# Third weights of the last four experts in two halves, and eight constant products ahead of the last second weights

## The diff under test

The third weights of experts 28 to 31 become eight pieces of 512 KB instead of four of 1 MB: first columns 0 to 511 of the four, then columns 512 to 1023. `pe_last` waits for the halves separately and reports each half as used after its own products. The expert pieces become 100, with the same bytes. The last eight take turns 92 to 99 of the 23 homes: extra0, extra1, T8, T8b, wr3, wr4, and the two `raw` tiles that pieces hz0 and hz1 use next; the 96 before ended at T8b. Eight products of a constant 128 x 128 tile with itself are put at the start of `pe_last`.

```diff
     for g in range(8):
         for name in ("gate", "up", "down"):
-            for e in range(4 * g, 4 * g + 4):
-                add("e_" + name, I["w_exp_" + name][0, e], slice(None))
+            for cut in (slice(0, 512), slice(512, 1024)) if (g, name) == (7, "down") else (slice(None),):
+                for e in range(4 * g, 4 * g + 4):
+                    add("e_" + name, I["w_exp_" + name][0, e], cut)
...
+    half = {(e, f): place["e_down"][4 * f + e] for f in range(2) for e in range(28, 32)}
...
     def pe_last(pe, w):
 
+        constant_products(pe, psum[3][:, 0:128], 8)
         for e in range(28, 32):
             w.wait_ge(*at_("loaded", expert["up", e]))
...
-        for e in range(28, 32):
-            w.wait_ge(*at_("loaded", expert["down", e]))
         for f in range(2):
+            for e in range(28, 32):
+                w.wait_ge(*at_("loaded", half[e, f]))
             for k in range(2):
                 for e in range(4):
                     o = 32 * e
-                    i = expert["down", 28 + e]
-                    t = pe.matmul(dps[f][o:o + 32, :], aT[:, k, o:o + 32], plain_of(i)[:, k, 512 * f:512 * f + 512], start=k == 0, stop=k == 1)
-                    if f == k == 1:
+                    i = half[28 + e, f]
+                    t = pe.matmul(dps[f][o:o + 32, :], aT[:, k, o:o + 32], plain_of(i)[:, k, :], start=k == 0, stop=k == 1)
+                    if k == 1:
                         t.then_inc(*did("w_used", "used", i))
-                    elif k == 1 and e == 3:
-                        t.then_inc(*did("last_pe", "last", "down"))
...
# ScalarE copies columns 0 to 511 of the result, VectorE the others:
-        w.wait_ge(*at_("last", "down"))
+        w.wait_ge(*at_("used", half[31, 0]))
...
-        w.wait_ge(*at_("used", expert["down", 31]))
+        w.wait_ge(*at_("used", half[31, 1]))
```

More of the change, by code:

```diff
@@ L301, in build @@
     moe0, moe1 = first["e_gate"], first["hz"]
-    expert = {(n, e): i for n in ("gate", "up", "down") for e, i in enumerate(place["e_" + n])}
+    expert = {(n, e): i for n in ("gate", "up", "down") for e, i in enumerate(place["e_" + n]) if e < 28 or n != "down"}
+    half = {(e, f): place["e_down"][4 * f + e] for f in range(2) for e in range(28, 32)}
     ffn = {(n, c): i for n in ("gate", "up", "down") for c, i in enumerate(place["f_" + n])}
@@ L1196, in down @@
         def down(e):
-            i = expert["down", e]
-            x = plain_of(i)
-            w.wait_ge(*at_("loaded", i))
+            ii = [expert["down", e]] if e < 28 else [half[e, f] for f in range(2)]
+            for i in ii:
+                w.wait_ge(*at_("loaded", i))
             w.wait_ge(*at_("dense", "scaled", e))
@@ L1202, in down @@
                 ps = yb[d // 2][0][:, 256 * (d % 2):256 * (d % 2) + 256]
+                x, o = (plain_of(ii[0]), 128 * d) if e < 28 else (plain_of(ii[d // 4]), 128 * (d % 4))
                 for k in range(2):
-                    t = pe.matmul(ps, x[:, k, 128 * d:128 * d + 128], dhs[e % 4][:, k, :], start=e == k == 0 and d % 2 == 0,
+                    t = pe.matmul(ps, x[:, k, o:o + 128], dhs[e % 4][:, k, :], start=e == k == 0 and d % 2 == 0,
                                   stop=False, skip_group_check=True)
             if e < 28:
-                t.then_inc(*did("w_used", "used", i))
+                t.then_inc(*did("w_used", "used", ii[0]))
             elif e == 31:
```

## The program it belongs to

```python
def hierarchical_moe(h, ...):
    ...                                  # router: combine (t, 32), two non-zero entries a token
    hg = jnp.einsum('td,edf->tef', t, w_gate)       # first weights,  1024 x 256 an expert
    hu = jnp.einsum('td,edf->tef', t, w_up)         # second weights, 1024 x 256
    act = jax.nn.silu(hg) * hu * combine[:, :, None]
    y = jnp.einsum('tef,efd->td', act, w_down)      # third weights,  256 x 1024
    return y.reshape(b, s, d)

# h = h + hierarchical_moe(rms_norm(h, norm_moe), ...);  x = rms_norm(h, norm_final)
# second block: proj = rmsnorm(x, attn_pre_norm) @ w_in_2; hz, hq, sq, ... are 512-column cuts of it
```

## Where the time went without the edit

| what | before |
|---|---|
| device time, median of 3 | 1048.92 us |
| span of the profiled execution | 1050.0 us |
| TensorE busy | 994.2 us (95%) |
| transfers from 560 to 678 us | 415 to 423 GB/s, 16 engines at a share of about 1.0 |
| transfers from 678 to 685 us | 228 GB/s, share 0.64 |
| granted clock, 656 to 660 / 664 to 668 us | 1.00 / 0.50 |
| granted clock, 620 to 624 / 624 to 628 us | 1.00 / 0.59 |
| TensorE busy from 710 to 760 and from 900 to 1000 us | 50.00 of 50.00 and 100.00 of 100.00 us |

### One profiled run, no edit

One profiled execution on the slowest core, in us unless ns is written; L12 is line 12 of the kernel. 1 busy time (PEld: TensorE's weight loads), 2 busy tenths in 40 slices (PEclk: granted clock), 3 DMA queues, 4 the chain that ended last, 5 costly groups with the idle time before them and its releaser, 6 DMA issues.

```text
span 1050.0 us, 19418 instructions
## 1 busy us (share of the span) xinstructions
PE 994.2 (95%) x8568; PEld 919.7 (88%) x8568; DVE 626.8 (60%) x833; ACT 514.3 (49%) x693; POOL 19.7 (2%) x23
## 2 busy tenths in 40 slices
PE   7999999999999999999996587799999999999998
PEld 6999999899989999997673455499999999999998
DVE  6798789868766875443110110189985755555566
ACT  5576497844675563523110111277666653443453
POOL 0000021001000000000000000000000000000000
PEclk9999999999999999999998988899999999999999
DMA  7665453446245357888999999954323356555531
GB/s 290 246 236 192 170 201 124 168 156 236 81 150 212 139 224 297 315 354 333 420 420 420 421 419 423 394 192 177 139 81 128 119 206 205 196 181 189 193 121 41
DMA packets 34871, 241.74 MB, mean 230 GB/s; under 512 B 4064, under 2 KB 4448, under 8 KB 6368
## 3 DMA queue, kind: packets, MB, share of 16 engines
q1 hardware_dynamic: 33264, 233.32, 58.3%
q0 software_dynamic: 1232, 6.99, 1.9%
q10 hardware_dynamic: 288, 0.15, 0.1%
HBM read 239.36 MB, written 1.08 MB: 229 GB/s over the span
## 4 chain that ended last, share of the span: by engine, by line
PE 76%; DMA 12%; DVE 7%; ACT 2%; SPq 2%; issue 1%; DVEq 0%; ACTq 0%
PE ps L479 18%; PE ps L481 18%; PE ps L480 18%; DMA wr<-in_c_weights 8%; PE ps L568 3%; PE ps L1278 3%; DMA T8b<-in_c_weights 3%; SPq L3053 2%; DVE wlo L2044 2%; PE ps L965 1%; PE ps L1228 1%; DVE xs L2276 1%; ACT whi L1388 1%; PE ps L1305 1%; PE ps L830 1%
## 5 line engine op out<-in xcount | busy, mean ns | idle before, releaser
L2044 DVE TENSOR_TENSOR wlo<-raw,whi 128x2048 fp32r<-128x2048 f32 (+1 forms) x119 | 271.2, 2282 | 113.7 <-ACT whi L1388 113.3
L479 PE MATMUL ps<-XUh,whi 128*128 128x256 f32 x992 | 280.4, 283 | 0.7 <-DVE wlo L2044 0.6
L480 PE MATMUL ps<-XUl,whi 128*128 128x256 f32 x992 | 276.2, 278 | 0.0
L481 PE MATMUL ps<-XUh,wlo 128*128 128x256 f32 x992 | 276.2, 278 | 0.0
L1388 ACT ACTIVATE whi<-raw 128x2048 fp32r<-128x2048 f32 (+1 forms) x119 | 225.0, 1893 | 47.7 <-PE ps L481 41.2
L479 PEld LDWEIGHTS ps<-XUh,whi 128*128 128x128 f32 x992 | 186.5, 188 | 2.7 <-issue 1.7
L480 PEld LDWEIGHTS ps<-XUl,whi 128*128 128x128 f32 x992 | 188.0, 189 | 0.7 <-issue 0.5
L481 PEld LDWEIGHTS ps<-XUh,wlo 128*128 128x128 f32 x992 | 186.2, 188 | 0.0
L2976 DVE SCALAR_TENSOR_TENSOR sphs<-sphs,wsl,ps 128x256 f32<-128x256 f32 x8 | 3.8, 480 | 91.0 <-ACT sphs L2009 71.8
L479 PE MATMUL ps<-ffnah,whi 128*128 128x256 f32 x176 | 49.5, 281 | 0.0
L480 PE MATMUL ps<-ffnal,whi 128*128 128x256 f32 x176 | 49.5, 281 | 0.0
(11 more groups left out here) (624 smaller groups left out, 2372.9 us busy)
## 6 DMA issues: line engine op xcount, KB each, us to landing
raw<-in_c_weights SPq DMA_DIRECT2D x137, 1024.0 KB, 4.9
wr<-in_c_weights SPq DMA_DIRECT2D x36, 1024.0 KB, 26.1
xhi<-in_c_weights SPq DMA_DIRECT2D x12, 1024.0 KB, 26.3
xlo<-in_c_weights SPq DMA_DIRECT2D x12, 1024.0 KB, 26.5
extra<-in_c_weights SPq DMA_DIRECT2D x10, 1024.0 KB, 27.5
T<-in_c_weights SPq DMA_DIRECT2D x5, 1024.0 KB, 26.1
T8b<-in_c_weights SPq DMA_DIRECT2D x5, 1024.0 KB, 26.4
acb<-sums POOLq DMA_DIRECT2D x4, 1024.0 KB, 4.9
```

Of the source, the lines that this page charges most:

```text
L479: pe.matmul(ps, h(k), xh(k), start=start and k == 0, stop=False, skip_group_check=loose)
L480: pe.matmul(ps, h(k), xl(k), start=False, stop=False, skip_group_check=loose)
L481: t = pe.matmul(ps, l(k), xh(k), start=False, stop=stop and k == kt - 1, skip_group_check=loose)
L2044: dve.tensor_tensor(l[:, 0:n], r, h[:, 0:n].bitcast(F32), ALU.subtract).then_inc(*did("w_lo", "split", i))
```

## On the chip

Run time stayed within half a per cent, up by 0.32%.

| what | before | after |
|---|---|---|
| device time, median of 16 runs each | 1047.89 us | 1051.28 us |
| range of the runs | 1045.33 to 1050.54 us | 1049.88 to 1057.15 us |
| ratio after to before, 95% interval | | 1.0032 (1.0021 to 1.0044) |
| span of the profiled execution | 1050.0 us | 1048.5 us |

The change makes the kernel about 3.4 us slower (1051.28 - 1047.89), and the interval lies clear of 1. The median is just past 0.3%, and the interval reaches to both sides of it. Its 16 runs lie in two groups of eight, 1045.33 to 1047.13 and 1048.66 to 1050.54 us, with the median in the gap between them, so a difference of about 1 us from it tells little.

The account below looks back on a forecast made before the run. Transfers at about 420 GB/s bound the kernel until the last third weights land at 673.48 us. Despite a 1.1 to 1.8 us gain, late hz1 delays the chain: 1048.92 + 2 = 1050.9; predicted 1050.8 us, range 1048.0 to 1053.2.

Parts of the forecast that it names:

- the raw tiles' loads come late and cost more than the halves bring: At hz0 and hz1: their loads start only after the last products, making the chain about 2 us later despite the gain.
- The size of that term: At the split of hz1: landing near 683 us, where ScalarE took it up at 680.85, makes the chain about 2 us later.
- the halves would bring 1.1 to 1.8 us: At the third products: the first half runs while the second half's weights land, gaining 1.1 to 1.8 us.
- the constant products would fill idle time: Before the second weights' products: constants fill part of 4.97 us idle; if the clock holds, input comes over 2 us earlier.
- the clock might fall again because of the gap: At the second weights' products: a shorter 2.43 us gap also preceded half clock, so the gain might be below 1.8 us.
- TensorE would not give the delay back: From 710 us on: TensorE is busy without a gap, so the chain's delay of about 2 us stays.
- smaller transfers might be slower, the way to 1053 us: At the half pieces: slower movement, clock not holding, hz1 and hq0 sharing engines with mask loads: 4 us or more; slower 0.20.

## Afterwards

### Why the prediction came near the time, and where it was wrong

The main cause: cutting four pieces into eight moved the last two of them into the two `raw` tiles that the next stage's first two weight pieces (hz0, hz1) need, so those could not be loaded ahead. They were issued at about 677.5 us, after the last third products, when the transfers had run dry (8 GB/s from 674 to 676 us, none from 676 to 678); hz1 landed 7.03 us after its issue, and ScalarE, VectorE and then TensorE came about 4 us later than before. With the second halves put into the unused upper half of the first halves' tiles, and nothing else changed, the kernel took 1047.81 us instead of 1051.28; without the constant products the same move took it from 1049.86 to 1046.72. So the displaced loads cost 3.1 to 3.5 us in the medians, and 4.2 if the few runs that lie about 6 us above the others are left out. The constant products add 0.3 to 1.4 us, and the halves took off between nothing and 1.2 us; together that gives the 3.4 us.

Point by point:

- **That the raw tiles' loads come late and cost more than the halves bring: right, and it was the main cause.** From the start of the third products to the split of hz1 into high and low parts it was 11.2 us instead of 7.2. The forecast was 1050.8 us in a range of 1048.0 to 1053.2, the measured time 1051.28.
- **The size of that term: too small.** It took hz1 to land near 683 us, worked out from a last product at 675.6 us, 4.9 us for a load and 2.5 us for the one ahead of it. The queueing was right: 4.9 + 2.5 = 7.4 us against 7.03 measured. The 4.9 us were the median of all 137 raw loads, which says nothing of their queueing, but hz0 took just that. The start was wrong: the issue came at 677.5 to 677.9, not 675.6, and that is the whole of the miss, as 675.6 had the gain of the next point in it. The split of hz1 began at 684.93 instead of 680.85, 4.1 us later, where about 2 were forecast.
- **That the halves would bring 1.1 to 1.8 us: wrong, this is the step that failed.** It took the third products to start earlier by the constants' help, with their input ready by about 671.7 us. The input was ready at 673.7 (673.33 + 0.38), and the products started at 673.77, where it had been 673.61 before. They could not use weights that were already there; in each of the four experiments and in the change they waited about 0.5 us for the input and for no weights. The halves without constants and in the tiles of before took 1046.72 us, ratio 0.9992 (0.9980 to 1.0004): at most 0.2% by the interval, and 0.4 us by the trace.
- **That the constant products would fill idle time: wrong.** TensorE's idle time in front of `pe_last` is not a wait for weights. In the change, in the run with constants and the second halves moved back, and with constants alone, it idled 4.78, 4.65 and 4.71 us before the first constant product, and then spent 3.68 to 3.78 us on them at half clock. The clock did hold for the second weights' products behind them (granted clock 1.00 from 668 to 672 us in the change), which won back most of the 3.7 us. From ScalarE's read of the last first-weights products to the start of the third products it is 14.2, 14.0 and 14.2 us in those three (673.77 - 659.62, 673.96 - 659.94, 675.51 - 661.29) and 13.2 and 13.1 in the two kernels with halves and without constants (673.58 - 660.39, 673.23 - 660.14). So the constants cost about 1 us there, and 1.1 to 1.4 us in the medians (0.3 where the four high runs are left out). In the kernel before it was 13.5 us (673.61 - 660.13), with the wait for the last weights inside; constants alone took 1047.56 us against 1047.97, no difference that shows.
- **That the clock might fall again because of the gap: the gap's size was misjudged.** Since the constants came after the idle time, they did not prevent the fall; in the change the granted clock was 1.00 from 660 to 664 us, 0.68 in the microsecond from 664 and 0.50 from 665.
- **That TensorE would not give the delay back: right.** From the start of the split of hz1 to the end of the span it is 363.6 us in the change (1048.5 - 684.93), 362.7 in the change without constants (1047.2 - 684.52), 363.0 with the halves alone in the old tiles (1043.5 - 680.46) and 363.0 with constants alone (1045.7 - 682.74), whether the split came early or late.
- **That smaller transfers might be slower, the way to 1053 us: small.** From 660 to 664 and from 664 to 668 us the change moved 407 and 410 GB/s where the kernel before moved 418 and 428, and the kernel with halves in the old tiles and no constants (403 and 414 GB/s) was still no slower than before.

That the forecast came so near the time was in part luck. It added 2 us to 1048.92, while the kernel before stands at 1047.89 with more runs; from there its sum would have given 1049.9 us. The change itself was forecast as 1.9 to 2 us and was 3.4, and a time within 0.3%, held the likeliest at 0.73, was just passed by the median.

The Trainium skill, "Runtime: NRT & Kernel Launch", section "Instruction fetch mechanics", says that a taken branch whose target lies outside the instruction pages at hand makes the engine fetch that page before it goes on. `pe_last` stands behind two branches, of which the program of the second is skipped, and the idle time in front of it is listed as waiting for nothing that the profile shows; the trace agrees with such a stall, but no run here moved the branch to prove it. In all six traces one transfer of the instruction queue falls into this idle stretch (before in the microsecond from 662 us, in the change in the one from 661), about 2 to 3 us before TensorE's first product. Others come while TensorE is busy, and the trace does not say which engine they feed, so the cause stays argued.

### What to carry to other kernels

A change in the number of pieces in a rotation of buffers changes which buffer each later load falls on; before cutting a transfer finer, write out who holds the tiles of the next stage's first loads, and look for a window in which the transfers fall to zero. Half a piece needs half a tile: leaving both halves in the old one kept all of the prefetch. And before filling an idle stretch with warming work, read what ends it: an "issue" of 4.97 us was here no wait for data, and the products put there ran after it, not inside it.

### What the runs showed of the hardware that was not expected

**An idle stretch that filling work does not shorten.** In front of the first instruction behind the two branches TensorE idled 4.65 to 4.78 us in three kernels whose first products there need no loaded weights at all. In the three kernels without the constants it was 4.80 to 4.97 us.

**Two paces of the same products at the same granted clock.** Windows of 860 to 1000 us, in the kernel before, in the change with the second halves back in the old tiles, in the change, and in the kernel before with constants alone (time of the window, then busy time and instructions of TensorE, its weight loads, VectorE, ScalarE and GpSimd, granted clock, share of the transfer engines, GB/s):

```profile
860.00:1000.00 140.00, 140.00 (x1191) 140.00 (x1191) 74.41 (x50) 57.93 (x43) 0.00 (x0) 1.00 0.54 189
```

```profile
860.00:1000.00 140.00, 140.00 (x1191) 140.00 (x1190) 74.94 (x51) 57.39 (x43) 0.00 (x0) 1.00 0.54 188
```

```profile
860.00:1000.00 140.00, 140.00 (x1238) 140.00 (x1237) 77.64 (x53) 60.57 (x45) 0.00 (x0) 1.00 0.57 200
```

```profile
860.00:1000.00 140.00, 140.00 (x1237) 140.00 (x1237) 78.08 (x52) 58.69 (x43) 0.00 (x0) 1.00 0.56 199
```

TensorE is busy throughout and its granted clock is 1.00 in all four, yet two executions did 1191 products in 140 us and the others 1237 or 1238, 4% more. From 720 to 760 us all six still keep one pace (347 to 350 products in 40 us); the gap opens from about 840 us on. A single product with 256 columns is listed at 281 ns in the first two and 276 in the others. The stretch from the split of hz1 to the end was 369.2 us (1050.0 - 680.85) and 370.2 us (1051.4 - 681.19) in the two at the slower pace, against 362.7 to 363.6 in the four others. This is why the profiled span of before, 1050.0 us, lies above that of after, 1048.5. One execution of the kernel before and one of an experiment fell on the slow pace, while those of four kernels with the same products in this stretch did not, so it seems to go with the execution rather than with the change; the experiment's timed runs, too, fall in two groups 6 to 7 us apart (medians 1047.03 and 1053.74). The Trainium skill, "TensorE: Matmul & The Clock Gate", section "What's actually happening", gives the clock two levels, a factor of two apart; the rows agree for the clock (0.50 and 1.00), and this pace is no level of it. What sets it stays open.
